# Storing the rows of each weight unit in another order, and reading them back through a rearranged access pattern

## The edit

On the host, the 128 rows of a unit are stored in another order: old row 8e+j is put at row 16j+e, with e from 0 to 15 and j from 0 to 7. The load of a unit reads memory through a three-dimensional pattern (e, j, columns) that undoes this, so that partition 8e+j receives memory row 16j+e, which holds old row 8e+j. What stands in SBUF afterwards, the size of a unit, the number of loads and their waits are as before. Each row is still 4 KB of contiguous memory.

```diff
+ROW_STEP = 8
...
             def load(n):
-                sp.dma_start(ring[:, n % RING, :], stream[n]).then_inc(loaded[n % RING], 16)
+                sp.dma_start(ring[:, n % RING, :], stream[n].rearrange("(j e) d -> e j d", e=P // ROW_STEP)
+                             ).then_inc(loaded[n % RING], 16)
...
+    stream = np.ascontiguousarray(
+        stream.reshape(UNITS, P // ROW_STEP, ROW_STEP, D).transpose(0, 2, 1, 3)).reshape(UNITS, P, D)
```

## The computation

```python
h = rmsnorm(x, norm_mix_g[l])
proj = h @ w_in[l]
...
x = x + mixed @ w_out[l]
x = x + peer_ffn(rmsnorm(x, norm_ffn_g[l]), peer_w_query[l], ...)
# in peer_ffn, for each token and head:
top_s, pos = lax.top_k(cand, PEER_TOPK)
eidx = jnp.take_along_axis(cidx, pos, axis=-1)
u = expert_down[eidx]
act = jax.nn.gelu(jnp.einsum("chkd,cd->chk", u, xc), approximate=False)
vv = expert_up[eidx]
return jnp.einsum("chk,chkd->cd", g * act, vv)
```

## Baseline

| What | Value |
|---|---|
| time, median of 3 executions | 198.64 us (198.46 to 198.87) |
| the profiled execution's own time | 197.95 us |
| its span (slowest core, the core shown) | 196.2 us |
| spans of the eight cores | 193.1 to 196.2 us |
| PE busy | 100.9 us (51%) |
| DVE busy | 85.8 us (44%) |
| GpSimd (POOL) busy | 51.8 us (26%) |
| ACT busy | 39.3 us (20%) |
| moved by DMA | 61.31 MB, mean 313 GB/s |
| read from HBM | 61.04 MB |
| of it by loads from SyncE and ScalarE | 27.60 MB |
| of it by GpSimd's gathers | 33.56 MB |
| chain that ended last | DMA 61%, PE 24% |
| unit loads: issue to landing | 18.4 us median, 8.7 to 19.9 us |

### Its profile

One profiled execution on the slowest core, in us unless ns is written; L12 is line 12 of the kernel. 1 busy time (PEld: TensorE's weight loads), 2 busy tenths in 40 slices (PEclk: granted clock), 3 DMA queues, 4 the chain that ended last, 5 costly groups with the idle time before them and its releaser, 6 DMA issues.

```text
span 196.2 us, 2107 instructions; the slowest of 8 cores (193.1 to 196.2 us)
## 1 busy us (share of the span) xinstructions
PE 100.9 (51%) x810; PEld 51.0 (26%) x810; DVE 85.8 (44%) x213; ACT 39.3 (20%) x70; POOL 51.8 (26%) x45
## 2 busy tenths in 40 slices
PE   0089999999975746834127002673123330333072
PEld 0078988743431302401003001121001110011011
DVE  1277534001263200883340989863553543527501
ACT  2376444033320401022004021100000000001301
POOL 1003244000000000160533234342534425346500
PEclk9999999999999675795555555555555555555555
DMA  4999999999999999999999999999999999997760
GB/s 123 281 306 329 355 332 327 345 352 332 284 322 355 330 343 351 336 336 341 322 296 314 324 351 329 344 346 337 342 341 341 347 337 341 349 317 268 201 246 27
DMA packets 13170, 61.31 MB, mean 313 GB/s; under 512 B 1604, under 2 KB 1860, under 8 KB 9576
## 3 DMA queue, kind: packets, MB, share of 16 engines
q0 software_dynamic: 5184, 33.56, 50.8%
q1 hardware_dynamic: 7832, 27.60, 42.7%
q10 hardware_dynamic: 144, 0.01, 0.1%
HBM read 61.04 MB, written 0.13 MB: 312 GB/s over the span
## 4 chain that ended last, share of the span: by engine, by line
DMA 61%; PE 24%; issue 4%; POOL 4%; DVE 3%; ACT 2%; POOLq 1%; SPq 0%; DVEq 0%; ACTq 0%
DMA ring<-in_experts,expert 44%; DMA ring<-in_stream 14%; DMA ring<-in_experts,late_rows 3%; PE psum L681 3%; PE psum L666 3%; PE psum L740 2%; PE psum L721 2%; PE psum L723 2%; PE psum L722 2%; POOL ring L306 2%; PE psum L690 1%; PE psum L691 1%; PE psum L689 1%; POOL ring L321 1%; POOL ring L316 1%
## 5 line engine op out<-in xcount | busy, mean ns | idle before, releaser
L666 PE MATMUL psum<-ring,spread 128*32 128x256 f32 x256 | 31.4, 634 | 65.2 <-DVE spread L626 58.5
L306 POOL DMA_INDIRECT ring<-in_experts,expert x28 | 34.2, 1222 | 97.8 <-DVE expert L591 48.1
L619 DVE SCALAR_TENSOR_TENSOR ring<-ring,x_wide 128x1024 f32<-128x1024 f32 x32 | 38.7, 1223 | 32.5 <-DMA ring<-in_experts,expert 32.4
L666 PEld LDWEIGHTS psum<-ring,spread 128*32 128x32 f32 x256 | 9.2, 156 | 86.8 <-DVE spread L626 70.2
L418 ACT ACTIVATE gelu<-dots,stats 128x2 f32<-128x2 f32 x16 | 4.7, 296 | 74.9 <-DVE ring L619 74.9
L666 PE MATMUL psum<-ring,ffn_T 128*32 128x256 f32 x128 | 13.3, 534 | 10.0 <-DMA ring<-in_stream 9.7
L251 POOL TENSOR_TENSOR lo<-ring,hi 128x1024 fp32r<-128x1024 f32 x3 | 7.2, 2392 | 26.3 <-ACT hi L340 26.3
L681 PE MATMUL psum<-h_T,ring 128*128 128x256 f32 x16 | 6.7, 609 | 10.4 <-DMA ring<-in_stream 10.4
L666 PEld LDWEIGHTS psum<-ring,ffn_T 128*32 128x32 f32 x128 | 4.2, 141 | 17.5 <-DMA ring<-in_stream 15.9
L552 DVE MAX8 top<-psum 128x8 f32<-128x128 f32 x4 | 1.0, 290 | 17.7 <-PE psum L818 17.7
L340 ACT ACTIVATE hi<-ring 128x1024 fp32r<-128x1024 f32 x7 | 7.4, 1057 | 5.8 <-PE psum L691 4.0
(11 more groups left out here) (155 smaller groups left out, 143.3 us busy)
## 6 DMA issues: line engine op xcount, KB each, us to landing
ring<-in_stream SPq DMA_DIRECT2D x48, 512.0 KB, 18.4
x_T<-in_all_T SPq DMA_DIRECT2D x2, 512.0 KB, 7.5
squares_keys<-in_keys SPq DMA_DIRECT2D x2, 512.0 KB, 18.2
ring<-in_experts,expert POOLq DMA_INDIRECT x28, 11.6
x_own<-in_residual SPq DMA_DIRECT2D x1, 128.0 KB, 18.3
ring<-in_experts,late_rows POOLq DMA_INDIRECT x8, 7.2
out_x<-x_att SPq DMA_DIRECT2D x1, 128.0 KB, 1.7
mask<-in_hidden SPq DMA_DIRECT2D x1, 64.0 KB, 12.4
```

The costliest lines, as they stand in the source:

```text
L306: pool.indirect_dma_start(ring[:, 2 * home(g):2 * home(g) + 2, :].rearrange("p a d -> p (a d)"), None, experts, bass.IndirectOffsetOnAxis( ...
L619: dve.scalar_tensor_tensor(down_of(g), down_of(g), 1.0, x_wide[:, :, :].rearrange("p c n -> p (c n)"), ALU.mult, ALU.mult, accum_out=dots[ ...
L666: done = pe.matmul(target[c * OWN:(c + 1) * OWN, :], left, rows[:, c * QUARTER:(c + 1) * QUARTER], start=start, stop=stop)
```

## Forecast, written ahead of the run

Memory traffic was taken to bound the kernel where the change acts. A gain of 1% of the 80 us stream, 0.8 us, and nothing in the gathers gave 198.64 - 0.8 = 197.8 us, range 195.2 to 200.9 us.

## Timing with the edit

Change in run time: +13.2%.

The changed kernel took 224.99 us (median of 5 executions, 222.24 to 225.51), against 198.46 us of the kernel before on the same chip. The ratio is 1.132, with a 95% interval from 1.128 to 1.137: slower by 13%, or 26.5 us. In the profiled execution, as in one other, the cores of die 1 were quicker than those of die 0 (median spans 211.4 and 221.2 us); the ratio leaves these two out and rests on the other three.

The account below looks back on a forecast made before the run.

Parts of the forecast that it names:

- DMA traffic bounds the kernel where the change acts: While the units stream in, the 16 DMA engines are 0.99 to 1.01 busy, at 330 to 338 GB/s.
- memory's shared rate: In the stream, the limit was taken to be mostly the shared rate, as random gathers still move 342 GB/s.
- the stream's rate passes straight to the end: A load moving 1% faster over the stream's 80 us starts the gathers, and ends the kernel, 0.8 us earlier.
- alters only which addresses the sixteen engines read at the same time: In the unit loads, rows are read side by side instead of some way apart; no byte, 4 KB packet or wait removed.
- The gain of 0.8 us from neighbouring rows: In the stream, reading rows side by side was to gain 1% of the 80 us, 0.8 us.
- order in memory matters little: Gathers at random places move 342 GB/s, 1% to 4% above the ordered stream, so order seemed to matter little.
- in every window: While the units stream in, every window was said to show engines 0.99 to 1.01 busy, at 330 to 338 GB/s.
- The way to the slower side: Rows split worse over engines, or neighbouring rows collide in memory: stream falls 2% to 328 GB/s, kernel ends at 200.2 us.
- The gathers stay as they were: After the stream, the gathers keep their addresses and were to gain nothing.
- The added cost of issuing: On SyncE, 1.05 us per load against 1.53 us per 512 KB; up to 0.4 us more per load before it shows.

## Afterwards

### Why the prediction was wrong

The main cause of the measured time: the load now reads through a pattern whose outermost size is 16, where it was 128, and with that a 4 KB row takes a DMA engine 281 ns at the median instead of 159 ns (core 3, 20 to 60 us). The stream of weights falls from 333 to 241 GB/s in that stretch, and the chain reaches its first wait for experts 26.1 us later, of 27.0 us by which the span grew. That the outermost size is the cause, and not the order of rows in memory, comes out of six further kernels. With the new pattern kept and the rows of a block laid side by side again, the kernel took 223.1 us; with neighbouring rows at a step of 68 KB, 224.7 us; with the blocks 516 KB apart, 219.7 us; with the plain load and rows 64 KB apart, only 199.7 us. With a third dimension but 128 outermost it took 202.5 us. With the plain load cut into two halves of 64 partitions, with no new pattern at all, it took 229.0 us.

That the engines get in each other's way is shown: all sixteen stay busy (a share of 1.04), most 4 KB pieces are 1.6 to 1.9 times as long, and the gathers' 8 KB pieces, which the change left alone, take 407 ns instead of 309 ns at the median while the changed loads still run beside them. Where they meet is not shown. The slowing is there as well when each load covers only 64 partitions (304 ns a piece and 234 GB/s on core 3, 250 GB/s on core 4, 20 to 60 us), and wherever the rows lie in memory (223.1 us with the rows of a block side by side, 224.7 us with a step of 68 KB). So it goes with the shape of the load and not with the order of the rows. No record here names the engine or the partition of a piece, so how a pattern with 16 outermost is dealt out to the engines, and where its pieces meet, stays open; so does whether a pattern with 32 or 64 outermost would be spared, which wasn't tried.

Point by point:

- That DMA traffic bounds the kernel where the change acts was right. The engines' busy share is 1.04 after, and the loads' landing sets the chain. That the limit there is memory's shared rate was not so after the change: the same bytes from the same memory moved 28% slower.
- That the stream's rate passes straight to the end was right, and roughly sized. By that rule 80 us at 335 GB/s become 111 us at 241 GB/s, 31 us more. The first pieces of the gathers started 29.1 us later (114.5 against 85.5 us), and the kernel lost 26.5 us. Gathers and loads then shared the engines for 9.9 us, against 4.5 us before; how much of the difference that explains wasn't taken apart.
- The step that failed: the change "alters only which addresses the sixteen engines read at the same time". It also altered something in how a load is carried out: the pieces, equal in number and size, took an engine 281 ns at the median and not 159 ns, and they stayed slow wherever the rows lay. The sum put this at nothing for the forecast of 197.8 us; it was worth 26.5 us. Which addresses the engines read at the same time no record shows, before or after, and how a pattern of another shape is dealt out to them is not shown either.
- The gain of 0.8 us from neighbouring rows doesn't show. In the new pattern, neighbouring rows took 224.99 and 224.67 us, blocks of adjacent rows 223.1 us; the intervals of their ratios overlap. Whether the order gives 1% with the plain load was not measured. That order in memory matters little was right (rows 64 KB apart cost a plain load 0.6%), and was the reason to expect no gain rather than one of 1%. The stream was given as 330 to 338 GB/s "in every window", but that was two windows; the others of 10 us between 20 and 80 us ran from 317 to 349 GB/s, so that the gathers' 342 GB/s were no sign of room above it.
- The way to the slower side was named, rows split over the engines less well, but sized at 2% of the rate. It was 28% (241 against 333 GB/s). The 2% came from no row.
- The gathers stay as they were: right, 342 GB/s in both kernels from 150 to 170 us, and 309 ns for an 8 KB piece in both; only the first ones, beside the last loads, were slowed.
- The added cost of issuing was no matter: 0.58 us for a load where five were issued in a row, against 1.53 us that 512 KB take at 342 GB/s. The 1.05 us that the prediction took as the price of an issue held waiting too, as single issues before took as little as 0.33 us.

TensorE's busy time rose from 100.9 to 112.2 us, and its mean granted clock on core 3 fell from 0.690 to 0.634; at the lower clock the same matmuls take longer (those of L742, 128x512, at the mean 1018 ns from 50 to 60 us at a clock of 0.51, and 617 ns from 60 to 70 us at full clock). That the slower stream is the cause is not shown: with the plain load and rows 64 KB apart, at 326 GB/s, the busy time was 107.0 us at a clock of 0.656. It costs little here, as TensorE's part of the chain fell from 24% to 5%.

### What to carry to other kernels

When the access pattern of a load changes shape, ask first whether its outermost size and the partitions that one load covers stay as they were; only then ask where the bytes lie, which cost a plain load 0.6% here. Keep one load over all 128 partitions with 128 outermost on both sides: here a shape with 16 outermost, or two loads of 64 partitions, cost 13% and 16%. A DMA share near 1 together with fewer GB/s and the same packets (here 1.04, and 241 GB/s instead of 333) means that the pieces became slower; the durations of single pieces tell whether all are slower, as here, or a few are very long. An unchanged transfer whose pieces slow down only while the changed one runs (here 407 ns against 309 ns) shows that the two contend.

### What the runs showed that was not expected

- Undisturbed, an engine moves a 4 KB piece in 159 ns and a 2 KB piece in 84 ns, the same rate within 6%. The kernel whose loads came in halved pieces took 2% longer.
- With a plain load, rows of a unit 64 KB apart instead of 4 KB cost 0.6% (0.4% to 0.9%).
- The slowing isn't met to the same degree everywhere. In the changed kernel the cores moved from 240 to 270 GB/s between 20 and 60 us. In the run with blocks 516 KB apart, two cores of eight moved 305 GB/s while core 4 moved 244 GB/s with the same instructions, and core 0 took 215.3 us in one execution and 195.2 us in the other. Why is open.
